# A decoder trunk on one Trainium2 core: the order of work at two feed-forward seams and at the start of attention

### What is the reference?

```python
h = x + 0.5 * rmsnorm(swiglu(rmsnorm(x, ffn1_pre), ffn1_w_in, ffn1_w_out), ffn1_post)   # FFN 1, D_FF = 2816
u = rmsnorm(h, mix_pre)
P = u @ w_in                       # q, k, v of 8 attention heads, q/k/v/z of 8 delta heads, gates
branch_a = diff_attention(rope(q), rope(k), v) @ w_a_out
branch_b = gated_deltanet(...) @ w_b_out
h = h + rmsnorm((sigmoid(gate_a) * branch_a + sigmoid(gate_b) * branch_b) @ w_o, mix_post)
y = h + 0.5 * rmsnorm(swiglu(rmsnorm(h, ffn2_pre), ffn2_w_in, ffn2_w_out), ffn2_post)    # FFN 2
```

### What was edited?

Four things are done.

- At the seam of both FFNs, ten hidden tiles instead of sixteen are split ahead of the last activations of the first half; in the second half each step splits its unit of w_out first and then a hidden tile. The queue stores the last hidden tile's first half after ten loads and its second half after fourteen, and loads the rest in step with the units. In FFN 2 the transposes of finished chunks and their copies come two or three steps later.
- In FFN 2, `t_values` is cut into its four parts; one part goes ahead of each of the three chunks of the first gate tile and the last behind them.
- At the end of FFN 1 the sum of squares of the last chunk is made in two halves between `next_unit` calls, and two of the three chunks of head 0's v unit are made there (`value_unit`), before the last chunk of q and k; attention makes only the third. The first half of `next_unit(2, .)` waits for half of the last chunk's low parts.
- In attention's head 0, ScalarE's rotated copies no longer wait for VectorE's product with the cosine table; that product waits for them.

```diff
@@ attention_heads
                 wait(act, proj_mm, 3 * n + c - 7)
                 if kind in "qk":
                     j = 6 * x + g
-                    act.wait_ge(cos_done, j + 1)
                     if h is None:
                         wait(act, roped_odd if g % 2 else roped, g // 2)
                     else:
+                        act.wait_ge(cos_done, j + 1)
                         act.wait_ge(roped, j - 1 - ODD)
...
-                    wait(dve, proj_mm, 3 * n + c - 5)
+                    wait(dve, proj_mm, 3 * n + c - 7)
                     if h is None:
+                        dve.wait_ge(rot_done, 4 * j + 4)
                         wait(dve, roped_odd if g % 2 else roped, g // 2)
...
             def products(h):
-                for g in range(6, G):
-                    group(None, 0, g)
+                group(None, 0, G - 1)
@@ ffn_units
-    EARLY = {2: range(0, 3), 3: range(3, 6), 4: range(6, 9), 5: range(9, 13), 6: range(13, 16)}
+    EARLY = {2: range(0, 3), 3: range(3, 6), 4: range(6, 8), 5: range(8, 10)}
+    BEFORE = 10
...
-        for n in range(13):
+        for n in range(BEFORE):
             load_hid(sp, n)
         store_h(sp, FT - 1, 0)
-        for n in range(13, 16):
+        for n in range(BEFORE, BEFORE + 4):
             load_hid(sp, n)
         store_h(sp, FT - 1, 1)
-        for n in range(16, FT):
-            load_hid(sp, n)
         for h in range(6):
             for k in range(FT):
                 u = h * FT + k
                 if u + 8 < 6 * FT:
                     load_unit(sp, u + 8)
+                if h == 0 and BEFORE + 4 + k < FT:
+                    load_hid(sp, BEFORE + 4 + k)
...
-                if h == 0 and k < FT - 16:
-                    hid_high(act, 16 + k)
                 if u + 3 < 6 * FT:
                     unit_high(act, u + 3)
+                if h == 0 and BEFORE + k < FT:
+                    hid_high(act, BEFORE + k)
...
@@ tokens_ffn, TensorE
+            def sum_last_h(a):
+                pe.wait_ge(h_squared, 4 + a + 1)
+                for f in range(HALF * a, HALF * (a + 1)):
+                    mm = nc.tensor.matmul(m.ps[:, 5, 0:CH], m.cst[:, C_MEAN:C_MEAN + P], acc[:, f, :], start=(f == 0), stop=(f == KT - 1))
+                if a == 1:
+                    mm.then_inc(h_summed, 1)
+
+            def value_unit(c):
+                pe.wait_ge(u_lo, KT * (c + 1))
+                pe.wait_ge(next_lo, 3)
+                for f in range(KT):
+                    w = slice(f * P, (f + 1) * P)
+                    for i, (a, x) in enumerate(((m.w_hi, m.p_hi), (m.w_hi, m.p_lo), (m.w_lo, m.p_hi))):
+                        mm = nc.tensor.matmul(m.ps[:, 6 + c, 0:CH], a[:, 0, w], x[:, f, cols(c)],
+                                              start=(f == 0 and i == 0), stop=(f == KT - 1 and i == 2))
+                mm.then_inc(qk_mm, 1)
...
             next_unit(0, 0)
             next_unit(0, 1)
+            sum_last_h(0)
             next_unit(1, 0)
+            sum_last_h(1)
             next_unit(1, 1)
-            sum_h(2)
+            value_unit(0)
+            value_unit(1)
             pe.wait_ge(e.y_logged, 3)
             next_unit(2, 0)
             pe.wait_ge(h_logged, 3)
             next_unit(2, 1)
@@ outputs_ffn, VectorE
-            e.t_values(dve)
+            def rooted_chunk(c):
+                e.t_values(dve, c)
+                dve.wait_ge(rooted, 3 + c + 1)
...
-            e.vector(dve, lambda c: dve.wait_ge(rooted, 3 + c + 1), lambda: None, during)
+            e.vector(dve, rooted_chunk, lambda: e.t_values(dve, HALF - 1), during)
```

More of the change, by code:

```diff
@@ L311, in _ @@
                 sp.dma_start(m.keys_two[:, t, :], page_rows(cache_k, page_two[t], 0)).then_inc(m.keys_in[4 + t // (NPAGE // 2)], 16)
-            sp.wait_ge(proj_mm, 3 * NU - 6)
+            sp.wait_ge(proj_mm, 3 * NU - 8)
             sp.wait_ge(gate_taken, 3 * 2 * KT)
@@ L328, in take @@
                 bank = bank_of(h, k, g)
-                wait(act, proj_mm, 3 * n + c - 5)
+                wait(act, proj_mm, 3 * n + c - 7)
                 if kind in "qk":
                     j = 6 * x + g
-                    act.wait_ge(cos_done, j + 1)
                     if h is None:
@@ L2296, in t_differences, with t_values @@
             nc.gpsimd.tensor_tensor(t_val[:, T1, f, :], x_quarter(0, 1, f), x_quarter(0, 0, f), ALU.subtract).then_inc(e.d1, 1)
[L2298 to L2308, removed]
+    def t_values(dve, f):
+        dve.wait_ge(e.y2, f + 1)
+        nc.vector.scalar_tensor_tensor(out=t_val[:, N3, f, :], in0=x_quarter(0, 1, f), scalar=gain(0, f), in1=t_val[:, N4, f, :],
+                                       op0=ALU.mult, op1=ALU.subtract).then_inc(e.n3, 1)
+        dve.wait_ge(e.n3, f + 1)
+        nc.vector.scalar_tensor_tensor(out=t_val[:, T2, f, :], in0=x_quarter(0, 0, f), scalar=gain(0, f), in1=t_val[:, N3, f, :],
+                                       op0=ALU.mult, op1=ALU.subtract).then_inc(e.t2, 1)
+        dve.wait_ge(e.t2, f + 1)
+        nc.vector.scalar_tensor_tensor(out=t_val[:, N4, f, :], in0=x_quarter(1, 0, f), scalar=gain(1, f), in1=t_val[:, T2, f, :],
+                                       op0=ALU.mult, op1=ALU.subtract).then_inc(e.n4, 1)
     def t_high(act):
@@ L2666, in vector @@
                 u = h * FT + k
-                if h == 0 and k < FT - 16:
-                    hid_low(dve, 16 + k)
                 if u + 3 < 6 * FT:
                     unit_low(dve, u + 3)
+                if h == 0 and BEFORE + k < FT:
+                    hid_low(dve, BEFORE + k)
                 if h in (1, 3) and k > 0:
@@ L3181, in _ @@
                                            in1=m.cst[:, C_POS:C_POS + 16], op0=ALU.mult, op1=ALU.add).then_inc(lam_there, 1)
-            e.t_values(dve)
+            for f in range(HALF):
+                e.t_values(dve, f)
             e.low(2, 0)
@@ L3340, in sum_h @@
             def sum_h(c):
[L3341 to L3348, removed]
-                mm.then_inc(h_summed, 1)
+                pe.wait_ge(h_pooled, 3 * c + 3)
+                pe.wait_ge(e.y_copied, KT * c + 6)
+                for f in range(2):
+                    mm = nc.tensor.matmul(m.ps[:, 5, 0:CH], m.cst[:, C_MEAN:C_MEAN + P], acc[:, f, :], start=(f == 0), stop=(f == 1))
+                mm.then_inc(h_summed, 1)
+            def sum_last_h(a):
[13 more added lines that the diff above has]
+                mm.then_inc(qk_mm, 1)
             def next_unit(c, n):
-                pe.wait_ge(u_lo, KT * (c + 1) if c < 2 else 2 * KT + 2)
+                pe.wait_ge(u_lo, KT * (c + 1) if c < 2 else 2 * KT + 1)
                 pe.wait_ge(next_lo, n + 1)
                 for f in range(KT):
+                    if c == 2 and f == HALF:
+                        pe.wait_ge(u_lo, 2 * KT + 2)
                     w = slice(f * P, (f + 1) * P)
@@ L3672, in during @@
                         e.root_y(act, h // 2 - 1, 4)
-                    elif k in (16, 17, 18):
-                        row(3 * (h // 2 - 1) + k - 16)
+                    elif k in (18, 19):
+                        row(3 * (h // 2 - 1) + k - 18)
+                    elif k == 21:
+                        row(3 * (h // 2 - 1) + 2)
             def t_free():
@@ L3930, in during @@
                         e.sum_y(pe, c, 4)
-                    elif k == 15:
+                    elif k == 17:
                         turn(3 * c)
-                    elif k == 16:
+                    elif k == 18:
                         turn(3 * c + 1)
-                    elif k == 18:
+                    elif k == 21:
                         turn(3 * c + 2)
```

### Where does the old version spend its time?

How to read it: one execution, slowest core, us unless ns; L and a number is a source line. 1 busy time by engine, 2 the same in 40 slices (tenths; PEclk the granted TensorE clock), 3 DMA queues, 4 the chain that set the end, 5 groups by cost and what they waited for, 6 DMA issues and landing times. The chain is left out here.

```text
span 3641.5 us, 65166 instructions
## 1 busy us (share of the span) xinstructions
PE 3465.7 (95%) x25152; PEld 3289.1 (90%) x25152; DVE 2014.2 (55%) x3415; ACT 1493.2 (41%) x3083; POOL 770.0 (21%) x621
## 2 busy tenths in 40 slices
PE   8999989989999999989999999998999899998998
PEld 7999989988898888777988989997899799998998
DVE  7655556745554555543566566567432665555555
ACT  5222235635544555433344444344322632223444
POOL 3323201102222221000333223333000323231000
PEclk9999999999999999999999999999999999999999
DMA  4223246721212213793011111012332322223664
GB/s 160 84 71 89 71 146 212 224 86 54 66 63 83 62 60 96 256 370 128 20 37 36 42 42 39 22 31 78 127 93 77 107 74 86 74 86 111 202 194 137
DMA packets 343926, 372.72 MB, mean 102 GB/s; under 512 B 20980, under 2 KB 252222, under 8 KB 343502
## 3 DMA queue, kind: packets, MB, share of 16 engines
q1 hardware_dynamic: 334694, 339.49, 29.7%
q0 software_dynamic: 8880, 29.21, 2.2%
q10 hardware_dynamic: 84, 0.35, 0.0%
HBM read 297.42 MB, written 71.55 MB: 101 GB/s over the span
## 5 line engine op out<-in xcount | busy, mean ns | idle before, releaser
L657 PE MATMUL ps<-p_hi,w_hi 128*128 128x352 f32 x912 | 305.5, 335 | 3.4 <-PEq L120 1.5
L657 PE MATMUL ps<-p_hi,w_lo 128*128 128x352 f32 x912 | 294.5, 323 | 0.0
L657 PE MATMUL ps<-p_lo,w_hi 128*128 128x352 f32 x912 | 293.9, 322 | 0.0
L1923 PE MATMUL ps<-p_hi,w_hi 128*128 128x352 f32 x768 | 258.5, 337 | 0.0
L1923 PE MATMUL ps<-p_hi,w_lo 128*128 128x352 f32 x768 | 254.0, 331 | 0.0
L1923 PE MATMUL ps<-p_lo,w_hi 128*128 128x352 f32 x768 | 253.9, 331 | 0.0
L2762 PE MATMUL ps<-f_hid_hi,w_hi 128*128 128x352 f32 x528 | 172.0, 326 | 12.0 <-DVE w_lo L2438 12.0
L2762 PE MATMUL ps<-op_hid_hi,w_hi 128*128 128x384 f32 (+1 forms) x528 | 171.3, 324 | 12.5 <-DVE w_lo L2438 12.5
L1859 POOL TENSOR_TENSOR dl_mk<-dl_lo_t,cst 128x512 f32<-128x512 f32 x112 | 164.3, 1471 | 80.7 <-PE ps L2077 55.9
L657 PEld LDWEIGHTS ps<-p_hi,w_hi 128*128 128x128 f32 x912 | 173.0, 190 | 6.0 <-issue 3.0
L657 PEld LDWEIGHTS ps<-p_lo,w_hi 128*128 128x128 f32 x912 | 173.1, 190 | 0.0
(11 more groups left out here) (675 smaller groups left out, 10958.0 us busy)
## 6 DMA issues: line engine op xcount, KB each, us to landing
w_raw<-in_ffn_w_out_dram SPq DMA_DIRECT2D x136, 256.0 KB, 3.1
w_raw<-in_w_in_dram SPq DMA_DIRECT2D x67, 512.0 KB, 3.9
sa_v<-in_cache_v_dram SPq DMA_DIRECT2D x120, 256.0 KB, 6.7
w_raw<-in_ffn_w_in_dram SPq DMA_DIRECT2D x48, 512.0 KB, 4.9
sa_k<-in_cache_k_dram SPq DMA_DIRECT2D x72, 256.0 KB, 5.6
f_s<-in_ffn_w_out_dram SPq DMA_DIRECT2D x64, 256.0 KB, 3.2
pair_s<-in_ffn_w_out_dram SPq DMA_DIRECT2D x64, 256.0 KB, 3.1
d_hid<-f_gb SPq DMA_DIRECT2D x44, 264.0 KB, 2.1
```

Of the source, the lines that this page charges most:

```text
L657: mm = nc.tensor.matmul(m.ps[:, bank, 0:CH], a[:, k, w], b[:, f, cols(c)], start=(f == 0 and i == 0), stop=(f == KT - 1 and i == 2))
L1923: mm = nc.tensor.matmul(m.ps[:, (k + c) % 2, 0:CH], a[:, k, f * P:(f + 1) * P], x[:, f, cols(c)], start=(j == 0), stop=(j == len(terms) - 1))
```

### How long did it take before?

| | us |
|---|---|
| time before, median of 3 (3643.88 to 3648.87) | 3644.06 |
| the profiled execution, its own time | 3643.35 |
| span of its trace | 3641.5 |
| TensorE busy (matmul) | 3465.7 (95%) |
| VectorE busy | 2014.2 (55%) |
| ScalarE busy | 1493.2 (41%) |
| mean granted clock of TensorE | 0.98 |

### Did it help?

New time over old: 0.9896, so faster.

The changed kernel takes 3607.93 us (median of 4 runs, 3606.75 to 3609.13) against 3645.69 us before in the same comparison (median of 4, 3643.88 to 3648.87). The ratio is 0.9896, with a 95% interval of 0.9878 to 0.9913: faster by 32 to 44 us.

What follows compares the result with a forecast made beforehand. TensorE was taken to bound the kernel, standing idle four times where the change acts. Gains of 25 + 9.5 + 4.5 = 39 us, less 3 us for new short waits, gave 3608 us, range 3597 to 3624 us.

Steps and rivals of the forecast that it cites:

- The sum: Whole kernel: 25 us (seams), 9.5 us (FFN 2's start) and 4.5 us (end of FFN 1) make 39 us, less 3 us.
- The forecast of 25 us for this step: Both FFN seams: 1 to 2 us of the 12 us idle remain; 11 us and 1.5 us of clock from each.
- The lower clock behind each gap: Behind TensorE's four idle gaps: low granted clock, 0.57 and 0.90 behind two, estimated to lose 2 to 2.5 us each time.
- FFN 2's start: First gate chunk waits for one part of t_values instead of four: 8 us and 1.5 us of clock gained.
- some 2 us of wait coming back at the third gate chunk: FFN 2's start: since VectorE's total is unchanged, some 2 us of wait come back at the third chunk.
- VectorE's total unchanged: FFN 2's start: cutting t_values into parts leaves VectorE's total work the same.
- The end of the first FFN and attention's start: FFN 1's end: v groups fill the gap, spread sum ends 3.5 us earlier, stage about 4.5 us earlier; attention gains nothing more.
- ScalarE's chain hanging on the weights' load: Attention: ScalarE's chain hangs on the weights' load at 821 us, which follows the barrier.
- two v chunks: End of FFN 1: two v groups, 48 products and 7.6 us, fill the gap before the last q and k chunks.
- the 7.6 us which TensorE is spared in attention: Attention: the 7.6 us of work that TensorE no longer does there give nothing more.
- The 3 us taken off for new short waits: Whole kernel: 3 us subtracted from the 39 us sum for new short waits.

### Why the prediction of 3608 us was right, and where its steps were not

The forecast was 3608 us (3597 to 3624), faster; the kernel takes 3607.9 us, with a ratio of 0.9896 (0.9878 to 0.9913). The sum holds, some terms in it do not, and that they cancel to 0.1 us is chance: stages with unchanged code differ by up to 12 us between executions.

**The main cause is the two seams between the halves of the feed-forward networks.** In the kernel before, TensorE stood idle 12.0 and 12.2 us there. It had consumed three units of w_out; the fourth was split (into a high and a low part) by ScalarE and VectorE only behind the seventeenth hidden tile, whose load stood in the queue behind the store of the last hidden tile, which in turn waited for an activation that ScalarE did behind tiles 14 to 16. ScalarE at FFN 2's seam before (start, us, what, idle before): tiles 14 to 16, the activation and, behind the seventeenth tile at 3362.6, the fourth unit.

```profile
3356.61 1.48 ACT L2460 CAST op_hid_hi<-plain 128x384 fp32r<-128x384 f32 x3 [5.87 <-DMA plain<-d_hid]
3357.99 0.64 ACT L2538 ACTIVATE op_gb<-op_gb 128x528 f32<-128x528 f32 x1
...
3363.03 0.61 ACT L2434 CAST w_hi<-w_raw 128x512 fp32r<-128x512 f32 x1
```

Splitting ten tiles ahead and the fourth unit before the eleventh tile breaks this circle: the waits are 1.2 and 0.4 us, and the stretches of seven steps took 15.2 and 15.6 us instead of 27.5 and 28.7 us. With both seams alone put back, the same stretches took 27.9 us each, TensorE's wait was 23.2 us again and the time was 3634.1 us against 3641.3 us before in the same comparison (ratio 0.9980, 0.9970 to 0.9989; the changed kernel has 0.9896). The forecast of 25 us for this step compares with 25.4 us in the changed kernel's trace and with 21.8 to 23.1 us in three other kernels with the same seams, so its mechanism was right and its size is met to within some 3 us. The span as a whole became 36.0 us shorter.

**Which half of the seam change does it.** With sixteen tiles ahead and the new order within a step the seams cost 19.4 us more than in the changed kernel; with ten tiles ahead and the old order within a step, 10.1 us more. Against three other kernels with unchanged seams it is 15.8 to 17.1 us and 6.5 to 7.8 us. They overlap by 0.9 to 4.5 us, since both hold back the same fourth unit. The number of tiles, with the stores' place in the queue, is the larger; the two were not tried apart.

**The lower clock behind each gap** was estimated at 2 to 2.5 us, and taken at 1.5 us in the sum. Before, the granted clock was 0.57 of full speed (about the lower level, 1.2 GHz) behind the 9.7 us gap at the end of the first FFN, and 48 matmuls took 10.2 us there; they took 7.8 us in the changed kernel, where the clock was 1.00 and TensorE came to them without a pause. At the seams the stretches became 12.3 and 13.1 us shorter and the idle time in them 10.7 and 11.8 us, which leaves about 1.6 and 1.3 us for the clock, close to the 1.5 us of the sum. The Trainium skill, "TensorE: Matmul & The Clock Gate", Part 1, says that the array runs at 1.2 GHz when it has been idle and at 2.4 GHz when it has been busy. By that rule a closed gap returns more than its own length, and the traces agree with the 2.4 us above.

**FFN 2's start was right in size and wrong in mechanism.** The forecast was 9.5 us from cutting `t_values` (the four combinations of x) into parts, with some 2 us of wait coming back at the third gate chunk; the gain is 8.4 us, and 8.1 us of it went when t_values alone was put back in one piece. No wait came back at the gate chunks. It came later, 2.8 us at the first of the tiles made by seven smaller products, and the clock fell to 0.50 for the 3 us behind it. The idle time shrank by 7.6 us, so only 0.8 of the expected 1.5 us came from the clock. The forecast had VectorE's total unchanged, but its busy time rose from 2014.2 to 2019.2 us, nearly all of it here. The unit that TensorE waited for was split by ScalarE behind three activations and by VectorE behind ScalarE, and the activations had waited 6.49 us for VectorE:

```profile
2910.38 1.36 ACT L2509 ACTIVATE op_gb<-op_gb 128x352 f32<-128x352 f32 x3 [6.49 <-DVE op_gb L2558]
```

```profile
2912.28 0.69 DVE L2396 TENSOR_TENSOR w_lo<-w_raw,w_hi 128x512 fp32r<-128x512 f32 x1 [1.07 <-ACT w_hi L2392]
```

```profile
2913.03 0.59 PE L2752 MATMUL ps<-p_hi,w_hi 128*128 128x264 f32 x1 [2.76 <-DVE w_lo L2396]
```

VectorE came to those gate sums only at 2909.8 us, behind eight subtractions of low parts, the last four of which now run beside GpSimd's. The groups of VectorE's and GpSimd's instructions (mean ns of one behind the busy time), before:

```profile
L2327 DVE TENSOR_TENSOR op_t_lo<-op_t_val,op_t_hi 128x528 fp32r<-128x528 f32 x8 | 5.0, 699 | 0.0
```

```profile
L2338 POOL TENSOR_TENSOR op_t_lo<-op_t_val,op_t_hi 128x528 fp32r<-128x528 f32 x4 | 5.3, 1357 | 11.4 <-ACT op_t_hi L2322 11.4
```

and in the changed kernel, with the shortest, median and longest of VectorE's in the second line:

```profile
L2326 DVE TENSOR_TENSOR op_t_lo<-op_t_val,op_t_hi 128x528 fp32r<-128x528 f32 x8 | 9.6, 1265 | 0.0
```

```profile
L2326 DVE TENSOR_TENSOR op_t_lo<-op_t_val,op_t_hi x8: 700/1263/1837, 2900.3 to 2908.1; 128x528 fp32r<-128x528 f32 x8
```

```profile
L2337 POOL TENSOR_TENSOR op_t_lo<-op_t_val,op_t_hi 128x528 fp32r<-128x528 f32 x4 | 7.0, 1770 | 7.3 <-ACT op_t_hi L2321 7.3
```

The mean of 1265 ns hides two kinds: the first four, ahead of GpSimd's, took 700 ns each, as all eight did before, and the four beside GpSimd's took 1825 to 1837 ns. Together that is 4.6 us over the eight (9.6 - 5.0). The Trainium skill, "SBUF — State Buffer", section "SBUF: two separate sides", says that a GpSimd operation that reads SBUF and a VectorE operation with two SBUF inputs need the same pair of ports, and that whichever starts first holds it for its whole instruction while the other is blocked. The trace agrees: the four of GpSimd (from 2902.4, 2904.1, 2905.8 and 2907.6 us) and the last four of VectorE (from 2902.8, 2904.6, 2906.3 and 2908.1 us) start in turn, and both became longer, VectorE's by 1.1 us and GpSimd's by 0.4 us. With t_values in one piece again VectorE's eight ended before GpSimd's began, took 5.0 us (702 ns each), and the 2.8 us wait was gone. But that kernel moves more than this, and no run here kept GpSimd away from this place alone, so that the 4.6 us alone make the 2.8 us wait is argued, not shown.

**The end of the first FFN and attention's start was the step that failed.** The forecast was a stage 4.5 us shorter, nothing lost behind it, and ScalarE's chain hanging on the weights' load. The stage is 4.2 us shorter (40.3 to 36.1 us), but attention's start is 2.4 us longer (101.5 to 103.9 us), so the two give 1.8 us. Two things were overlooked. The change had swapped two operations of the first attention head (ScalarE's rotated copy now ahead of VectorE's product with the cosine table) and had moved two of the three chunks of its v unit into the gap ahead of the last q and k chunks of the first FFN.

First, the order of rotated copy and cosine product had been given no price. With the copy first, VectorE stands in program order at the fourth cosine product, which waits for ScalarE's fourth copy, and the low part of the next weights stands behind it: ScalarE split them at 805.7 us and VectorE came to them at 813.7 us. TensorE waited 9.1 us and made the next unit at about half clock. From the weights' arrival on ScalarE to the first key transpose it was 15.6 to 15.8 us in six traces with this order and 10.7 us in the two without. With the old order alone put back, attention's start was 102.8 us against 103.9 to 104.6 us, and the whole time 3604.7 us against 3637.9 us before in the same comparison (ratio 0.9903, 0.9886 to 0.9920), not to be told from the changed kernel's 0.9896. Only 1.1 to 1.8 us of the 5 us came through in that run: ScalarE had the weights later after the end of the first FFN (13.1 us against 10.8 to 11.6 us), and the key transposes ran at half clock behind a wait of 4.2 us.

Second, two v chunks were said to fill the gap. They take 7.8 us, and without them the gap is only 4.3 us, since the other parts of the change had shortened it from 9.7 us. With the v unit back in attention the end of FFN 1 took 34.4 us instead of 36.0 to 36.1 us and attention's start 104.2 us, as in the other kernels with the new order (103.9 to 104.6 us), so these chunks cost 1.6 us. They did not cost the whole 3.5 us by which they are longer than the gap, because they also keep the clock up: with the gap open it was 0.52 behind it, and the last 48 products took 9.4 us instead of 7.8 us. That the 7.6 us which TensorE is spared in attention give nothing there was right. The gain at this place is thus that of the other two parts, which were not tried apart. One is the split sum: the 4.9 us of its 16 matmul records, which stood behind all the products of chunk 1, now lie between them, and ScalarE's root of it comes earlier. The other is that the first half of the last chunk's products waits for only half of its low parts.

**The 3 us taken off for new short waits** had no mechanism behind them. They stand against 2.4 us lost in attention's start, 1.9 us more before the first seam and 2.2 us less in the untouched middle, the last two of which differ as much between executions of the same code (1937.4 to 1949.1 us for the middle, 501.3 to 503.4 us for the beginning).

### What carries over to other kernels?

Where an engine prepares work in program order for another, look for a circle of the kind preparation - load - store - activation - preparation, and prepare only so much ahead as is needed until the circle is through; the next piece that the busy engine will ask for goes before any piece that may wait for a load. Before work is moved into a gap, measure the gap that is left when the other parts of the change are done; and when two operations are swapped, read what stands behind each in its engine's order. Parts of a change worth a few us are read between two fixed instructions of the trace, since the whole time of this kernel moves by more.

### What did the runs show of the hardware?

A wait of 2.8 us was followed by a granted clock of 0.50 over the next 3 us in FFN 2's start; the waits of 1.2 and 0.4 us at the seams were not followed by a fall. Between them the length of a wait does not settle it: in the kernels with one other part put back, waits of 1.7, 1.7, 1.9 and 2.2 us at the seams left the clock at 1.00, and one of 1.9 us (with the old order of the rotated copies, seam of FFN 1) was followed by 0.63:

```profile
505.20:508.00 2.80, 2.80 (x12) 2.80 (x13) 2.09 (x4) 2.14 (x5) 0.00 (x0) 0.63 0.92 297
```

VectorE's and GpSimd's subtractions of 128 x 528 from SBUF took 0.70 and 1.36 us apart and 1.83 and 1.77 us beside each other. And the same code from attention to the output products took from 1937.4 to 1949.1 us in eight traces; in one of its windows the granted clock was 0.95 in the slowest of them (1949.1 us; sixteen tiles ahead, units first) and 0.99 in one of the fastest (1938.3 us; the v unit back in attention):

```profile
1650.00:1900.00 250.00, 237.76 (x1724) 217.90 (x1715) 137.00 (x250) 99.05 (x224) 67.03 (x52) 0.95 0.16 47
```

```profile
1650.00:1900.00 250.00, 239.10 (x1677) 221.23 (x1674) 140.49 (x250) 101.71 (x244) 68.15 (x54) 0.99 0.12 34
```

Why the clock differs there was not looked for.
